# Two of layer 0's gate/up tiles at a time by seven half products, in chunks of four tiles

## The edit

For 20 of layer 0's 22 hidden tiles, the gate products of two tiles become one set, and the up products another. The weights of two tiles are seen as two by two blocks (even and odd input tiles, first and second output tile), the operand as two by two (even and odd input tiles, columns 0 to 383 and 384 to 767). Seven products of 4 input tiles by 384 columns, of blocks and of sums of blocks, replace the eight; VectorE forms the sums of weights and operands and puts the seven results together. The norm therefore also writes unrounded rows. Two tiles are still done by four whole units, in a first chunk of their own; the others follow in five chunks of four, each with its eight down units. The loops over tiles in this part are written out.

```diff
...
+FFN_CHUNKS0 = [(0, 2)] + [(2 + f0, nf) for f0, nf in split_width(FFN // P - 2, 4)]
+LOW_WORDS = T + 2 * TX + 2 * T + 5 * T
+LOW_AT = (4096, 5632, 4864, 6400, 0, 1792, 2560, 3328)
...
+        def plan_section(l, c, first, tiles):
+            sec = dict(l=l, c=c, first=first, pairs=tiles // 2, p0=cnt["p"], pair0=cnt["pair"], u=cnt["u"],
+                       base=2 * wslot(cnt["u"]), g=cnt["g"], sets=[], tiles=CHUNKS[l][c][0],
+                       opening=not any(("sec", l, i) in plan for i in range(c)))
+            for i in range(sec["pairs"]):
+                for kind in ("gate", "up"):
+                    sec["sets"].append(dict(kind=kind, p=cnt["p"], pair=cnt["pair"], tile=first + 2 * i,
+                                            before=cnt["w4"], r=(use_ring(), use_ring())))
+                    cnt["w4"] = sec["sets"][-1]["r"][0]
+                    cnt["p"] += 1
+                cnt["pair"] += 1
+            if 7 * len(sec["sets"]) % 4:
+                flips.append(cnt["u"])
+            plan["sec", l, c] = sec
...
         def plan_ffn(l, chunks, gated, rings=()):
             for c, (f0, nf) in enumerate(chunks):
-                for i in range(nf * (2 if gated else 1)):
+                plain = nf * (2 if gated else 1)
+                if l in FAST:
+                    plain = 4 if c == 0 else 0
+                for i in range(plain):
                     plan_unit(("up", l, c, i), r=rings[i] if c == 0 and i < len(rings) else None)
+                if l in FAST and nf > plain // 2:
+                    plan_section(l, c, plain // 2, nf - plain // 2)
+                if nf <= 4:
+                    narrow.update({cnt["u"] + m: nf // 2 for m in range(KD)})
                 plan_square(("down", l, c), ADA_DOWN0 if l == 0 and c == len(chunks) - 1 else ())
+        FAST = (0,)
+        CHUNKS = {0: FFN_CHUNKS0 if 0 in FAST else FFN_CHUNKS, 1: FFN_CHUNKS}
         plan_wout(0)
-        plan_ffn(0, FFN_CHUNKS, True, plan_hosted_norm(1))
+        plan_ffn(0, CHUNKS[0], True, plan_hosted_norm(1))
...
+            def fast_lowers(sec):
+                for st in sec["sets"]:
+                    p = st["p"]
+                    a11, a12, a21, a22 = blocks(st)
+                    for q, src in ((0, a11), (1, a12), (4, a21), (5, W4), (6, a22)):
+                        s = slot_of(sec, 7 * p + q)
+                        pool.wait_ge(PH["fast", "hi"], 7 * p + q + 1)
+                        ins = pool.tensor_tensor(half_slot(wlo, s), src, half_slot(whi, s).bitcast(F32), ALU.subtract)
+                        if q >= 5:
+                            ins.then_inc(raw_free[st["r"][q - 5] % RING], 1)
+                        else:
+                            ins.then_inc(PH["fast", "lop"], 1)
...
+            def fast_upper(sec, i):
+                st = sec["sets"][i // 7 - sec["p0"]]
+                p, q = st["p"], i % 7
+                a11, a12, a21, a22 = blocks(st)
+                if q == 0:
+                    r = st["r"][0]
+                    act.wait_ge(landed[r % RING], ring_total[r])
+                elif 2 <= q <= 5:
+                    act.wait_ge(PH["fast", "sum"], 4 * p + (2, 1, 3, 4)[q - 2])
+                act.activation(half_slot(whi, slot_of(sec, i)), (a11, a12, W2, W1, a21, W4, a22)[q],
+                               ACT.Copy).then_inc(PH["fast", "hi"], 1)
...
+            def fast_section(sec):
+                l, n = sec["l"], FAST_N[sec["l"]]
+                h, s1, mid, sg, hid = fast_parts(n)
+                done, out = PH["fast", "done"], PH["fast", "out"]
+                def hidden_tiles(st, i):
+                    act.wait_ge(PH["fast", "hid"], 2 * st["pair"] + 2)
+                    act.activation(ahi[:, st["tile"] + i, 0:n].rearrange("p (a b) -> p a b", a=2), hid[:, 2 * i:2 * i + 2],
+                                   ACT.Copy).then_inc(PH[f"ffn{l}", "hi"], 1)
+                for at, st in enumerate(sec["sets"]):
+                    p = st["p"]
+                    b1 = banks(sec, st)[0]
+                    for q in range(7):
+                        act.wait_ge(done, 7 * p + q + 1)
+                        if q == 0:
+                            if p:
+                                act.wait_ge(out, 4 * (p - 1) + 1)
+                            if at == 0 and sec["opening"]:
+                                act.wait_ge(*when((f"ffn{l}", "lo"), 2))
+                            act.activation(s1, b1, ACT.Copy).then_inc(PH["fast", "copy"], 1)
+                        fast_next(sec, 7 * p + q + 4)
+                        if st["kind"] == "up" and q == 0:
+                            act.wait_ge(out, 4 * (p - 1) + 4)
+                            act.activation(sg, sg, ACT.Silu).then_inc(PH["fast", "silu"], 1)
+                        if st["kind"] == "gate" and at and q < 2:
+                            hidden_tiles(sec["sets"][at - 1], q)
+                for i in range(2):
+                    hidden_tiles(sec["sets"][-1], i)
...
+            def fast_operands(l, half):
+                for at, a in enumerate(T_ORDER):
+                    act.wait_ge(PH["fast", "tsum"], T_BEFORE[l] + 4 * half + (4 if l == 0 else at + 1))
+                    act.activation(t_pieces(l, a, half)[0], t_sum(l, a, half), ACT.Copy).then_inc(PH["fast", "thi"], 1)
...
+                    l = FAST_NORM.get(i)
+                    dst = full_row(l, k) if l in FAST else hhi[:, k]
                     for q, (t0, w) in enumerate(ranges):
-                        ins = act.activation(hhi[:, k, t0:t0 + w], tmp[:, k % 2, t0:t0 + w], ACT.Identity,
+                        ins = act.activation(dst[:, t0:t0 + w], tmp[:, k % 2, t0:t0 + w], ACT.Identity,
                                              bias=shift(k, q))
+                    if l in FAST:
+                        ins.then_inc(PH["fast", "full"], 1)
+                        act.wait_ge(PH["fast", "full"], T_BEFORE[l] + k + 1)
+                        ins = act.activation(hhi[:, k, 0:n], dst, ACT.Copy)
...
+                def operands(q, j):
+                    if q in (0, 1, 5):
+                        k, t0 = 2 * j + (q > 0), h if q == 5 else 0
+                        return hhi[:, k, t0:t0 + h], hlo[:, k, t0:t0 + h]
+                    return t_piece(sec["l"], {2: 1, 3: 0, 4: 2, 6: 3}[q], j)
+                for at, st in enumerate(sec["sets"]):
+                    p = st["p"]
+                    b1, b26, b57, b34 = banks(sec, st)
+                    outs = (b1, b26[:, 0], b26[:, 1], b57[:, 0], b57[:, 1], b34[:, 0], b34[:, 1])
+                    for q in range(7):
+                        s = slot_of(sec, 7 * p + q)
+                        if q in (2, 3):
+                            pe.wait_ge(PH["fast", "lod"], 2 * p + q - 1)
+                        elif q >= 5:
+                            r = st["r"][q - 5]
+                            pe.wait_ge(raw_free[r % RING], r // RING + 1)
+                        else:
+                            pe.wait_ge(PH["fast", "lop"], 3 * p + (q + 1 if q < 2 else 3))
+                        if at == 0 and q in (0, 1, 3, 5):
+                            take_group(sec["g"] + (q + 1) // 2)
+                        elif q == 0 and at >= 2:
+                            pe.wait_ge(PH["fast", "copy"], p - 1)
+                        elif at and q in (1, 3, 5):
+                            pe.wait_ge(out, 4 * (p - 1) + {1: 1, 3: 3, 5: 4}[q])
+                        for j in range(4):
+                            if at == 0 and sec["opening"] and q == 2 and j % 2 == 0:
+                                pe.wait_ge(PH["fast", "tlo"], T_BEFORE[sec["l"]] + 2 * j + 4)
+                            xhi, xlo = operands(q, j)
+                            pe.matmul(outs[q], half_slot(whi, s)[:, j], xlo, start=j == 0, stop=False)
+                            pe.matmul(outs[q], half_slot(wlo, s)[:, j], xhi, start=False, stop=False)
+                            mm = pe.matmul(outs[q], half_slot(whi, s)[:, j], xhi, start=False, stop=j == 3)
+                        mm.then_inc(done, 1)
+            def fast_ffn(l, chunks, ranges, h_ready):
+                for c, (f0, nf) in enumerate(chunks):
+                    if c == 0:
+                        first_units([("up", l, 0, 0), ("up", l, 0, 1)], lambda b: ranges, h_ready)
+                        ada_turn(*HOSTED[1 + 2 * l][1])
+                        for b in range(2, 4):
+                            unit(("up", l, 0, b), hhi, hlo, ranges)
+                    p = None
+                    if sets_of(l, c):
+                        fast_section(plan["sec", l, c])
+                        p = sets_of(l, c)[-1]["p"]
+                        pe.wait_ge(PH["fast", "copy"], p + 1)
+                    down_pair(l, c, nf, f0, ranges, p)
+                    groups = ADA_DOWN0 if l == 0 and c == len(chunks) - 1 else ()
+                    for b in range(1, KD):
+                        if b > 1:
+                            if p is not None and b < 4:
```

(246 more changed lines are left out.)

143 lines of the change are left out of this document (124 added, 19 removed).

## The program it belongs to

```python
def modulate(x, g, shift, scale):
    return rmsnorm(x, g) * (1.0 + scale) + shift

def swiglu(h, wg, wu, wd):
    return (jax.nn.silu(h @ wg) * (h @ wu)) @ wd
...
        x = x + g2 * swiglu(modulate(x, n_ffn, sh2, sc2), wg, wu, wd)
        if need_ctx:
            xc = xc + cg1 * oc
            xc = xc + cg2 * swiglu(modulate(xc, n_ffn, csh2, csc2), wg, wu, wd)
```

## Where the time went without the edit

| what | value |
|---|---|
| median of 3 runs (lowest, highest) | 2484.01 us (2483.6, 2484.45) |
| span of the profiled execution | 2480.8 us |
| PE busy | 2402.4 us, 97% of the span, 13237 matmuls |
| DVE, ACT, POOL busy | 941.1, 887.4, 852.9 us |
| PE in the chain that ended last | 86% |
| costliest lines in that chain | L1670 22%, L1671 21%, L1672 21% |

### Its profile

How to read it: one execution, slowest core, us unless ns; L and a number is a source line. 1 busy time by engine, 2 the same in 40 slices (tenths; PEclk the granted TensorE clock), 3 DMA queues, 4 the chain that set the end, 5 groups by cost and what they waited for, 6 DMA issues and landing times.

```text
span 2480.8 us, 34754 instructions
## 1 busy us (share of the span) xinstructions
PE 2402.4 (97%) x13237; PEld 1892.2 (76%) x13237; DVE 941.1 (38%) x1440; ACT 887.4 (36%) x1690; POOL 852.9 (34%) x705
## 2 busy tenths in 40 slices
PE   6999999999999999899899999999999998999998
PEld 4776666788888888687577778888887656888887
DVE  5556632411111113555357331111527666422322
ACT  4336632321121122343556332222423564422331
POOL 1223002223323233352002345445644532444443
PEclk9999999999999999999899999999999999999999
DMA  8630027322222213421020243333333201333332
GB/s 268 187 111 10 2 90 239 89 67 60 62 65 59 68 53 108 122 68 37 7 44 18 86 120 100 93 101 94 103 93 79 80 1 35 94 102 94 98 98 76
DMA packets 336116, 209.76 MB, mean 85 GB/s; under 512 B 29315, under 2 KB 308588, under 8 KB 335986
## 3 DMA queue, kind: packets, MB, share of 16 engines
q1 hardware_dynamic: 333330, 201.98, 28.1%
q10 hardware_dynamic: 2592, 5.96, 0.7%
q0 software_dynamic: 64, 0.04, 0.0%
HBM read 205.82 MB, written 2.12 MB: 84 GB/s over the span
## 4 chain that ended last, share of the span: by engine, by line
PE 86%; DVE 4%; issue 4%; ACT 2%; DMA 1%; POOL 1%; SPq 0%; DVEq 0%; ACTq 0%; POOLq 0%
PE G L1670 22%; PE G L1671 21%; PE G L1672 21%; PE G L1889 5%; PE G L1917 4%; PE G L1902 4%; PE G L1754 1%; POOL wlo L961 1%; PE G L1861 1%; PE G L1935 1%; PE G L1694 1%; PE G L1712 1%; PE G L1695 1%; PE G L1696 1%; DVE ssq L2189 1%
## 5 line engine op out<-in xcount | busy, mean ns | idle before, releaser
L961 POOL TENSOR_TENSOR wlo<-raw,whi 128x512 fp32r<-128x512 f32 x564 | 745.9, 1344 | 1386.6 <-ACT whi L1155 1386.5
L1155 ACT ACTIVATE whi<-raw 128x512 fp32r<-128x512 f32 x564 | 325.4, 624 | 1199.8 <-PE G L1672 1081.4
L1670 PE MATMUL G<-big_a,whi 128*128 128x512 f32 x2016 | 740.3, 367 | 2.2 <-POOL wlo L961 1.5
L1671 PE MATMUL G<-big_a,wlo 128*128 128x512 f32 x2016 | 728.1, 361 | 0.0
L1672 PE MATMUL G<-big_a,whi 128*128 128x512 f32 x2016 | 724.5, 359 | 0.0
L1670 PEld LDWEIGHTS G<-big_a,whi 128*128 128x128 f32 x2016 | 379.9, 188 | 76.3 <-issue 12.6
L1671 PEld LDWEIGHTS G<-big_a,wlo 128*128 128x128 f32 x2016 | 379.8, 188 | 63.3 <-issue 6.7
L1672 PEld LDWEIGHTS G<-big_a,whi 128*128 128x128 f32 x2016 | 378.8, 188 | 60.2
L1670 PE MATMUL G<-big_b,whi 128*128 128x512 f32 x856 | 315.3, 368 | 0.9 <-issue 0.9
L1671 PE MATMUL G<-big_b,wlo 128*128 128x512 f32 x856 | 315.5, 369 | 0.0
L1672 PE MATMUL G<-big_b,whi 128*128 128x512 f32 x856 | 314.3, 367 | 0.0
(11 more groups left out here) (270 smaller groups left out, 2215.2 us busy)
## 6 DMA issues: line engine op xcount, KB each, us to landing
raw<-in_l_ada_w_dram SPq DMA_DIRECT2D x84, 512.0 KB, 4.8
raw<-in_l_ffn_w_gate_dram SPq DMA_DIRECT2D x44, 512.0 KB, 3.8
raw<-in_l_ffn_w_up_dram SPq DMA_DIRECT2D x44, 512.0 KB, 3.8
raw<-in_l_ffn_w_down_dram SPq DMA_DIRECT2D x32, 512.0 KB, 4.0
raw<-in_w_up_dram SPq DMA_DIRECT2D x32, 512.0 KB, 4.0
raw<-in_w_down_dram SPq DMA_DIRECT2D x32, 512.0 KB, 4.0
raw<-in_w_in_dram SPq DMA_DIRECT2D x28, 512.0 KB, 3.8
raw<-in_l_w_in_dram SPq DMA_DIRECT2D x24, 512.0 KB, 4.0
```

The source lines that it names most:

```text
L961: ins = pool.tensor_tensor(wlo[:, u % 2, k:k + 4], raw[:, r % RING, k:k + 4], whi[:, u % 2, k:k + 4].bitcast(F32), ALU.subtract)
L1155: act.activation(whi[:, u % 2, k:k + 4], raw[:, r % RING, k:k + 4], ACT.Copy).then_inc(hi_done, 1)
L1670: pe.matmul(o, whi[:, u % 2, k], rlo[:, k, t0:t0 + w], start=k == order[0], stop=False)
L1671: pe.matmul(o, wlo[:, u % 2, k], rhi[:, k, t0:t0 + w], start=False, stop=False)
```

## Measured

The edit saved 1.3% of the run time.

The changed kernel took 2451.7 us (median of 4 runs, 2448.37 to 2455.27) against 2484.23 us (4 runs): a ratio of 0.987, 95% interval 0.9856 to 0.9884, 32.5 us less. The profiled execution, the fastest of the four, took 2448.37 us with a span of 2446.6 us, 34.2 us under the span before.

A forecast was written before the change was run, and what follows sets the result against it. The prediction took TensorE, by its matmul spacing, to bound layer 0's gate/up loop: 42 us saved (336 to 294), about 8 us returned on the path, so 2450 us, 34 us less, range 2441 to 2468.

The forecast's parts named there:

- The spacing: Layer 0's gate/up sets: 84 matmul spaces of 0.175 us, 14.7 us against 16.8; 20 sets go from 336 to 294 us.
- Room on the other engines: Within a 14.7 us set, VectorE needs some 10 us; ScalarE has seven roundings at 0.63 us, GpSimd five subtractions at 1.32.
- the slower case that the prediction named: Gate/up sets: VectorE passes at 1.83 us need about 35 us a tile pair against TensorE's 29.4; kernel 2506 us; slower 0.05.
- Five turns from a chunk's sets to its down products: Last hidden tile's chain of 4 to 5 us behind 4.2 us of down products: about 1 us in each of five chunks.
- 3 us at the first chunk: First chunk of two tiles: no down products cover the last hidden tile's chain, 3 us added.
- 1 us in the norm: In the norm, the second rounding adds 1 us on the path.
- The prediction's three returns: Time added on the path: five turns at about 1 us, first chunk 3 us, norm 1 us; put at about 8 us.

## Looking back

### Why the prediction was right

The main cause is that TensorE alone sets the pace of layer 0's gate/up products, and that the half products leave out an eighth of their columns: these products, for 20 tiles, went from 336.0 to 291.4 us, 44.6 us less, and the kernel from 2484.2 to 2451.7 us. A set is the seven half products that stand in for two tiles' gate (or up) products, a section four sets. Doing one of the seven products twice put 41.6 us back into those stages (2494.5 us). Leaving nine of a set's 84 matmuls out took 31.2 us off them (2421.5 us). The shorter chunks with whole products took 2490.4 us, so the chunks only cost.

Point by point:

- **The spacing, taken as 0.175 us for 384 columns by going between 512 and 256, and 42 us saved.** It measured 0.1734 us, with no gap between matmuls or sets over 58.25 us. The term was 2.6 us too small: 41.6 us are the product left out, and 3.0 us come from the shape, since two matmuls of 384 columns cost a little less (0.347 us) than one of 512 and one of 256 together (0.35 us).
- **Room on the other engines, with some 10 us of VectorE in a set of 14.7 us.** VectorE was busy for 37.6 us in a section, 9.4 us a set of 14.56. With nine matmuls of a set fewer the same work fitted into 13.0 us a set, and TensorE still didn't wait. So the slower case that the prediction named, VectorE setting the pace at 2506 us, was not near.
- **Five turns from a chunk's sets to its down products, at about 1 us each.** Mis-sized: down products of four tiles took 33.74 us where the longer chunks give 33.60 for the same work, 0.14 us a turn. The chain of the last tiles took 4.1 us to their first residue, and the 4.2 us of down products laid ahead of it hide all but that.
- **3 us at the first chunk, which has no such cover.** Mis-sized: it cost 5.45 us. TensorE waited 3.5 us for the second tile's residue. About 1.55 us of that go with the operand sums (with those sums cut to 16 columns the wait was 1.97 us); in the trace it is ScalarE that rounds them first. Behind the wait matmuls of 512 columns went at 0.42 us instead of 0.23, at a granted clock of 0.50. That second part, most of the remaining 1.9 us, was missing from the sum.
- **1 us in the norm, for its second rounding.** Its stretch to the end of the first two units grew by 1.6 us, from 27.8 to 29.4. How much of that the rounding makes stays open: with the same norm the stretch took 27.8 us in the kernel with one product done twice and 28.7 in those with nine matmuls left out and with the operand sums cut, and with the shorter chunks and no second rounding 28.2.
- **Not seen: the modulation tiles in the last down products.** They wait for weights that were hidden before: 4.87 us in place of 1.97 for the first, 4.9 in place of 3.6 up to the next norm, some 4.3 us together. With the shorter chunks and whole products, whose down units run one after the other, the first took 2.85 us and the second the same 4.9. So the second comes with the chunks, and some 2 us of the first with the changed kernel's interleaved first two down units, as far as the chain of waits shows it; the order was not tried by itself.

The mechanism was right; that the total was met so closely (2450 forecast, 2451.7 measured) was luck. The prediction's three returns, 5, 3 and 1 us, add to 9, and it went on with 8. The stages returned 12.5 us, and the saving was 44.6, not 42. The turns were put too dear by some 4 us and the saving too small by 2.6; against that the first chunk and the modulation tiles were put too cheap by some 7, and the two norms by 1. These nearly cancel.

### What to carry to other kernels

Where TensorE's matmuls followed each other without a gap and the other engines were busy for a seventh to a third of the time, trading columns for VectorE sums paid at the full price of the columns; read that price from start to start of matmuls, not from their durations. Look for the returns at the seams: a chunk of two tiles laid bare 2 us of a chain that four tiles just hid, and other work in front of that chain (1.55 us here) added to it. A wait can also cost half to all of its own length again: behind 2 and 3.5 us of waiting, the first chunk's down products lost another 1.9 to 3.1 us, most of it at half the clock.

### What the runs showed of the hardware

- TensorE's granted clock fell to 0.50, its lower level of 1.2 GHz, behind idle stretches of 2 us (with and without half products) and of 3.5 us, in the middle of a kernel that ran at 1.00 on both sides. In the changed kernel's first down products, which took 5.45 us more than their work, the wait was 3.52 us and matmuls at half the pace account for most of the other 1.9. With one product done twice, the same stretch lost 6.6 us behind the same wait. Not every such wait did this: behind 1.97 us of waiting at 936 us of the changed kernel, and behind 2.78 us at 439 us of the kernel before, the clock stayed at 1.00. What made the difference stays open.
- Weight loads are reported as busy for all of the 58.25 us of a section, at 188 ns each and 173 ns apart. That does not make them the limit: loads of 189 ns stood beside matmuls of 256 columns that came 117 ns apart, and the spacing went with the columns, at 0.45 to 0.46 ns a column for 256, 384 and 512. Whether fewer loads would bring the spacing down was not tried.
- VectorE's sums of two SBUF operands and GpSimd's subtractions hold each other up. The same sum of 512 columns took 0.69 and 1.81 us in two sets that follow each other; the longer one started 0.02 us after a GpSimd subtraction of 1.29 us, while sums out of the accumulators kept 0.96 us beside one. In all 20 sets it went by that: 0.69 us in the 9 where VectorE started first, 1.59 us or more in the 11 where GpSimd did. Two of them:

```profile
613.24 0.69 DVE L2952 TENSOR_TENSOR scr<-scr,raw 128x512 f32<-128x512 f32 x1
614.75 0.96 DVE L3009 TENSOR_TENSOR scr<-G,scr 128x768 f32<-128x768 f32 x1 [0.82 <-PE G L2337]
...
627.96 1.81 DVE L2952 TENSOR_TENSOR scr<-scr,raw 128x512 f32<-128x512 f32 x1
```

```profile
613.38 1.71 POOL L1120 TENSOR_TENSOR wlo<-raw,whi 128x512 fp32r<-128x512 f32 x1 [0.79 <-ACT whi L1333]
...
627.94 1.29 POOL L1120 TENSOR_TENSOR wlo<-raw,whi 128x512 fp32r<-128x512 f32 x1 [0.63 <-ACT whi L1333]
```

The Trainium skill, "SBUF — State Buffer", section "Who interferes with whom", says that a VectorE instruction with two SBUF inputs contends with a GpSimd instruction that reads SBUF, and that the one issued first holds the other off. By that rule the trace agrees: at 613 us VectorE started first and GpSimd's took 1.71 us, at 628 us GpSimd started first and VectorE's took 1.81. It cost nothing here, as both had room.
